# One phase ahead of the SSD scan: norm, q/k/v, xBC and attention on a shared timetable

**Trace summary.** One profiled execution on the slowest core, in us unless ns is written; L12 is line 12 of the kernel. 1 busy time (PEld: TensorE's weight loads), 2 busy tenths in 40 slices (PEclk: granted clock), 3 DMA queues, 4 the chain that ended last, 5 costly groups with the idle time before them and its releaser, 6 DMA issues.

```text
span 2783.7 us, 34525 instructions; the slowest of 8 cores (2772.9 to 2783.7 us)
## 1 busy us (share of the span) xinstructions
PE 2389.5 (86%) x11962; PEld 1124.6 (40%) x11962; DVE 1269.5 (46%) x1678; ACT 661.7 (24%) x1220; POOL 708.9 (25%) x809
## 2 busy tenths in 40 slices
PE   6676794489855579899999999999999999999793
PEld 4332452354422234344444444444444444444341
DVE  6577648857778841211111334222131222316577
ACT  3434315833344334311101120000000000002222
POOL 0435200011287830011111231211202111125233
PEclk9888896689988789999999999999999999999897
DMA  8433540034300013344444753544444444453234
GB/s 238 83 73 59 83 70 6 1 62 76 61 1 1 1 32 62 51 75 73 73 83 84 167 106 58 93 74 78 72 79 72 79 72 83 68 84 55 43 69 138
DMA packets 34152, 197.48 MB, mean 71 GB/s; under 512 B 4160, under 2 KB 6592, under 8 KB 14400
## 3 DMA queue, kind: packets, MB, share of 16 engines
q0 software_dynamic: 23904, 158.61, 34.2%
q1 hardware_dynamic: 10080, 36.68, 4.1%
HBM read 344.30 MB, written 8.39 MB: 127 GB/s over the span
## 4 chain that ended last, share of the span: by engine, by line
PE 73%; DVE 12%; issue 4%; ACT 4%; POOL 3%; DMA 3%; DVEq 1%; POOLq 0%; ACTq 0%; SPq 0%
PE pb L466 56%; PE pb L787 11%; DMA arena<-w_ple_proj 2%; DVE arena L1355 2%; DVE arena L1199 1%; DVE arena L1312 1%; DVE arena L1327 1%; POOL arena L1485 1%; PE pb L730 1%; DVE arena L1450 1%; PE pb L638 1%; DVE arena L1309 1%; DVE arena L1405 1%; POOL arena L1517 1%; DVE arena L1217 1%
## 5 line engine op out<-in xcount | busy, mean ns | idle before, releaser
L466 PE MATMUL pb<-arena 128*128 128x512 bf16 x7872 | 1745.4, 383 | 37.7 <-DVEq L433 10.1
L466 PEld LDWEIGHTS pb<-arena 128*128 128x128 bf16 x7872 | 775.4, 99 | 993.6 <-issue 97.3
L787 PE MATMUL pb<-arena 128*128 128x512 bf16 x1408 | 304.9, 379 | 6.7 <-DVE arena L1431 6.7
L1396 DVE TENSOR_TENSOR arena<-pb,arena 128x512 f32<-128x512 f32 x224 | 155.0, 692 | 225.1 <-PE pb L787 153.3
L1199 DVE SCALAR_TENSOR_TENSOR arena<-arena 128x512 f32<-128x512 f32 x264 | 234.6, 889 | 29.0 <-DVE arena L1199 0.9
L1100 ACT ACTIVATE arena<-pb 128x512 f32<-128x512 f32 x88 | 52.2, 597 | 785.5 <-DVE pb L1411 785.5
L787 PEld LDWEIGHTS pb<-arena 128*128 128x128 bf16 x1408 | 137.3, 98 | 174.3 <-issue 9.5
L1411 DVE TENSOR_TENSOR pb<-pb,arena 128x512 f32<-128x512 f32 x120 | 83.5, 697 | 241.2 <-PE pb L466 240.9
L1431 DVE TENSOR_TENSOR arena<-pb,arena 128x512 bf16<-128x512 f32 x88 | 60.9, 692 | 245.3 <-PE pb L466 241.5
L1590 POOL TENSOR_TENSOR arena<-arena 128x512 f32<-128x512 f32 x88 | 111.2, 1264 | 236.2 <-ACT arena L1100 236.2
L1581 POOL TENSOR_TENSOR arena<-arena 128x512 f32<-128x512 f32 x90 | 113.7, 1264 | 157.6 <-ACT arena L1080 156.2
(11 more groups left out here) (192 smaller groups left out, 2179.0 us busy)
## 6 DMA issues: line engine op xcount, KB each, us to landing
arena<-w_in POOLq DMA_DIRECT2D x56, 1024.0 KB, 10.3
arena<-w_gate POOLq DMA_DIRECT2D x22, 1024.0 KB, 10.1
arena<-w_up POOLq DMA_DIRECT2D x22, 1024.0 KB, 10.1
arena<-w_down POOLq DMA_DIRECT2D x20, 1024.0 KB, 9.4
arena<-xpq SPq DMA_DIRECT2D x4, 2048.0 KB, 22.0
arena<-xq SPq DMA_DIRECT2D x4, 2048.0 KB, 14.0
arena<-w_ssd_br POOLq DMA_DIRECT2D x8, 1024.0 KB, 10.2
arena<-w_o POOLq DMA_DIRECT2D x8, 1024.0 KB, 14.0
```

The costliest lines, as they stand in the source:

```text
L466: ins = e.matmul(out=bk[:, 0:MW], lhsT=wb[:, k, cb * 128:(cb + 1) * 128], rhs=src[:, k, tg * MW:(tg + 1) * MW], start=(k == 0), stop=(k == ...
L787: ins = e.matmul(out=bk[:, 0:MW], lhsT=wdn[:, k, cb * 128:(cb + 1) * 128], rhs=ACTT[:, ring + k, tg * MW:(tg + 1) * MW], start=(k == 0), s ...
L1396: e.tensor_tensor(out=hv, in0=acc.bank(key)[:, 0:MW], in1=hv, op=ALU.add).then_inc(s_acc_dve, 1)
```

**Timings so far.**

- time, median of 3 runs: 2792.34 us (2788.07 to 2917.86)
- span of the profiled execution, slowest core: 2783.7 us (all cores 2772.9 to 2783.7)
- TensorE matmul busy: 2389.5 us (86%)
- VectorE busy: 1269.5 us (46%)
- ScalarE busy: 661.7 us (24%)
- GpSimd busy: 708.9 us (25%)
- chain that ended last: PE 73%, DVE 12%, issue 4%, ACT 4%, POOL 3%, DMA 3%
- mean granted TensorE clock: 0.929

**Task.**

```python
u = rmsnorm(h, g_mix)
q, k, v, z, xbc, dt_raw, g_a, g_s = split(u @ w_in)
q, k = rope(q), rope(k)
attn = sliding_window_sink_attention(q, k, v, sinks)   # blocks of 128 queries, 256 keys
    # m = max(scores.max(-1), sink); e = exp(scores - m)
    # probs = e / (e.sum(-1) + exp(sink - m)); out = probs @ v
xbc = silu(causal_depthwise_conv(xbc, conv_w, conv_b))  # width 4, 3072 channels
xs, bm, cm = split(xbc)
dt = softplus(dt_raw + dt_bias)
y = ssd_chunked(xs, dt, -exp(a_log), bm, cm) + d_skip * xs
y = rmsnorm(y * silu(z), g_ssd)
h += (sigmoid(g_a) * (attn @ w_attn_br) + sigmoid(g_s) * (y @ w_ssd_br)) @ w_o
h += (silu(f @ w_gate) * (f @ w_up)) @ w_down           # f = rmsnorm(h)
h += sigmoid(rmsnorm(h) @ w_ple_gate) * (p @ w_ple_proj)
return rmsnorm(h)
```

**Change tried.** There is one timetable up to the scan. The own norm comes first (two quarters of 256 tokens ahead of the ticks, two beside the q projections), then q, k and v with the four quarters of the prefix norm beside them, then 44 xBC blocks (20 of the prefix, 24 of the own tokens) of 1,024 tokens, two units each. Attention is cut into 32 pieces (a block of 128 queries by 4 heads), which start every 2.6 ticks; the mask is added by a matmul with the identity, the exponentials are left unnormalised in bf16, a column of ones beside V gives their sum, and the output is divided after the product and turned back. The first tap of the convolution with its bias is on ScalarE, three taps are on VectorE, and SiLU is a tanh on ScalarE and a product on VectorE (weights and bias of the convolution are halved at the start). The convolution has three buffers, x quarters rotate through three, and the four chunks of weights of the halo columns are no longer loaded by themselves. The rotary sum moves to GpSimd, the gain and rstd product of the own norm to VectorE. PSUM in this phase is three banks for projections, one for norm sums and state, a pair for scores and two for the rest.

```diff
...
-        PT_DENSE = ([("x", n) for n in range(4 * NG)] + [("dt",)] + [("x", n) for n in range(4 * NG, 20 * NG)] + [("h", b) for b in range(20, 24)] + [("vp",)]
-                    + [("k", "p", u) for u in range(2)] + [("k", "k", u) for u in range(2 * NG)] + [("v", ti) for ti in range(NT)] + [("q", "q", u) for u in range(8 * NG)])
-        TICKS = len(PT_DENSE)
-        x_tick = {n: t for t in range(TICKS) for n in [PT_DENSE[t][1] if PT_DENSE[t][0] == "x" else None] if n is not None}
-        DT_TICK = 4 * NG
...
-        MN_TICK = {}
-        for q in range(NQ):
-            for step in range(6):
-                MN_TICK[5 + 9 * q + step] = (q, step)
...
+        QKV = ([("q", b, tg) for tg in range(NG) for b in range(8)] + [("k", b, tg) for tg in range(NG) for b in range(2)]
+               + [("v", ti, 0) for ti in range(NT)] + [("vp", 0, 0), ("kp", 0, 0), ("kp", 1, 0), ("dt", 0, 0)])
+        X0 = len(QKV)
+        CONVB = ([("p", blk) for blk in (16, 17, 0, 1, 2, 3, 4, 5, 6, 7, 18, 8, 9, 10, 11, 19, 12, 13, 14, 15)]
+                 + [("m", blk) for blk in (20, 21, 22, 23, 16, 17, 18, 19) + tuple(range(16))])
+        NPB = 20
+        NCB = len(CONVB)
+        TICKS = QKV + [("x", n, tg) for n in range(NCB) for tg in range(NG)]
+        NTK = len(TICKS)
+        ROPE = {u: r for r, u in enumerate(u for u in QKV if u[0] in ("q", "k", "kp"))}
...
+        DTP = X0 - 1
+        DTM = X0 + 54
...
+        NORM_AT = {2: 0, 3: 4, 4: 8, 5: 11, 6: 14, 7: 18}
+        SILU_OF = (6, 10, 15, 20)
+        S1_TICK = {X0 + t0 + c: (g, c) for g, t0 in enumerate((15, 23, 33, 43)) for c in range(NT)}
+        SC_TICK = {X0 + 1 + (13 * n) // 5: n for n in range(4 * NT)}
+        PT_TICK = {t + 2: n for t, n in SC_TICK.items()}
+        PV_TICK = {t + 3: n for t, n in SC_TICK.items()}
+        AT_TICK = {t + 4: n // 4 for t, n in SC_TICK.items() if n % 4 == 3}
...
+                def norm_sum(i, j):
+
+                    bk = claim(nsb, ("ps", i), "act") if j == 0 else nsb.bank(("ps", i))
+                    e.wait_ge(s_psq, 4 * i + j + 1)
+                    for kk in range(4):
+                        ins = e.matmul(out=bk[:, 0:256], lhsT=C("ones"), rhs=sqp[j % 2][:, kk, :], start=(j == 0 and kk == 0), stop=(j == 3 and kk == 3))
+                    ins.then_inc(s_ps if j == 3 else s_psm, 1)
+
+                def norm_sum_added(i):
+
+                    bk = claim(nsb, ("ps", i), "act")
+                    e.wait_ge(s_pad, 4 * (i - 4) + 4)
+                    for j in range(4):
+                        ins = e.matmul(out=bk[:, 0:256], lhsT=C("ones"), rhs=ssm[:, j, :], start=(j == 0), stop=(j == 3))
+                    ins.then_inc(s_ps, 1)
...
+                def scores(n):
+
+                    j, b, hh = n // 4, n % 4 // 2, n % 2
+                    hs = slice(hh * 64, (hh + 1) * 64)
+                    if n == 0:
+                        e.wait_ge(s_rope, len(ROPE))
+                    bk = claim(prb, ("sc", n), "act")
+                    for half in range(2):
+                        o = bk[:, half * 512:(half + 1) * 512]
+                        e.matmul(out=o, lhsT=identb, rhs=bc(maskb[0 if j else 1].unsqueeze(1), [128, 2, 256]), start=True, stop=False)
+                        for i in range(2):
+                            ins = e.matmul(out=o[:, i * 256:(i + 1) * 256], lhsT=QT[hs, b * 4 + half * 2 + i, j * 128:(j + 1) * 128],
+                                           rhs=KT[hs, b, j * 128:j * 128 + 256], start=False, stop=(i == 1))
+                    ins.then_inc(s_pair, 1)
+
+                def probs_turned(n):
+
+                    e.wait_ge(s_ex, n + 1)
+                    bk = claim(paux, ("pt", n), "act").bitcast(BF16)
+                    for kb in range(2):
+                        for i in range(4):
+                            ins = e.transpose(out=bk[:, (kb * 4 + i) * 128:(kb * 4 + i + 1) * 128], in_=attE[n % 2][:, i, kb * 128:(kb + 1) * 128], identity=identb)
+                    ins.then_inc(s_paux, 1)
...
+                def values(n):
+
+                    j, u = n // 4, n % 4
+                    if n == 0:
+                        e.wait_ge(s_vone, 1)
+                    e.wait_ge(s_paux_act, paux.freed(("pt", n)))
+                    bk = claim(paux, ("pv", n), "dve")
+                    for i in range(4):
+                        for kb in range(2):
+                            ins = e.matmul(out=bk[:, i * 65:(i + 1) * 65], lhsT=attP[n % 2][:, kb * 4 + i, :], rhs=Vt[:, j + kb, u, :], start=(kb == 0), stop=(kb == 1))
+                    ins.then_inc(s_paux, 1)
...
+                for i in range(2):
                     for j in range(4):
-                        i = 4 * q + j
-                        e.wait_ge(s_psq, i + 1)
-                        for kk in range(4):
-                            ins = e.matmul(out=bk[:, 0:256], lhsT=C("ones"), rhs=sqp[i % 2][:, kk, :], start=(j == 0 and kk == 0), stop=(j == 3 and kk == 3))
-                        ins.then_inc(s_aux if j == 3 else s_psm, 1)
-
+                        norm_sum(i, j)
...
+                for t in range(NTK):
+                    what, a, b = TICKS[t]
+                    if what == "q":
+                        e.wait_ge(s_ut, 2 * (b + 1))
+                        w, ci = early_chunk(("q", a // 2))
+                        early_proj(("q", a, b), "dve", w, a % 2, UT, b * MW, (b + 1) * MW)
+                        early_used(("q", a // 2))
+                    elif what == "k":
+                        w, ci = early_chunk(("k", 0))
+                        early_proj(("k", a, b), "dve", w, a, UT, b * MW, (b + 1) * MW)
+                        early_used(("k", 0))
...
+                        tag, blk = CONVB[a]
+                        key = ("x" + tag, blk // 2)
+                        w, ci = early_chunk(key)
+                        if blk >= 20 and b == 0:
+                            if blk == 20:
+                                e.wait_ge(s_uth, 1)
+                            chalo(blk, w)
+                        early_proj(("x", a, b), "act", w, blk % 2, UTp if tag == "p" else UT, b * MW, (b + 1) * MW)
+                        early_used(key)
                     if open_rot is not None:
-                        rot(open_rot[0], open_rot[1], 128 if open_rot[0] == "p" else MW)
-                    open_rot = (d[1], d[2]) if d[0] in ("k", "q") else None
-                    if t == DT_TICK + 2:
+                        rot(open_rot, 128 if open_rot[0] == "kp" else MW)
+                    open_rot = (what, a, b) if what in ("q", "k", "kp") else None
+                    for i in range(2, NJ):
+                        if i < 4 and NORM_AT[i] in (t, t - 1):
+                            norm_sum(i, 2 * (t - NORM_AT[i]))
+                            norm_sum(i, 2 * (t - NORM_AT[i]) + 1)
+                        if i >= 4 and t == NORM_AT[i] + 2:
+                            norm_sum_added(i)
+                    if t == DTP + 2:
                         cumulate("p", dtv_p[:, 1, :, :], 0)
-                    if MN_TICK.get(t, (0, 0))[1] == 2:
-                        q = MN_TICK[t][0]
-                        e.wait_ge(s_mss, 2 * (q + 1))
-                        bk = claim(aux, ("ms", q), "act")
-                        e.matmul(out=bk[:, 0:256], lhsT=C("ones"), rhs=ssm[q % 2], start=True, stop=True).then_inc(s_aux, 1)
+                    if t == DTM:
+                        dtproj("m", UT)
+                    if t == DTM + 2:
+                        cumulate("m", dtv_m[:, 1, :, :], 4)
                     if open_state is not None:
                         s1_state(open_state)
                     open_state = None
                     if t in S1_TICK:
                         open_state = S1_TICK[t][0] * NT + S1_TICK[t][1]
                         s1_tokens(open_state)
-                rot(open_rot[0], open_rot[1], MW)
+                    if t in SC_TICK:
+                        scores(SC_TICK[t])
+                    if t in PT_TICK:
+                        probs_turned(PT_TICK[t])
+                    if t in PV_TICK:
+                        values(PV_TICK[t])
+                    if t in AT_TICK:
+                        outputs_turned(AT_TICK[t])
...
-                def scores(j):
-                    for quad in range(4):
-                        bk = [claim(aux, ("sc", j, quad, hh), "dve") for hh in range(2)]
-                        for i4 in range(4):
-                            h = quad * 4 + i4
-                            hh = h % 2
-                            ins = e.matmul(out=bk[hh][:, (i4 // 2) * 256:(i4 // 2) * 256 + 256], lhsT=QT[hh * 64:(hh + 1) * 64, h // 2, j * 128:(j + 1) * 128],
-                                           rhs=KT[hh * 64:(hh + 1) * 64, h // 8, j * 128:j * 128 + 256], start=True, stop=True)
-                            if i4 >= 2:
...
+                ssd_main()
                 barrier(e, "pe", 2)
...
+                def first_tap(n):
```

(207 more changed lines are left out.)

874 lines of the change are left out of this document (378 added, 496 removed).

**Predicted.** Bound changes by stage: TensorE full in own xBC, idle time on the path in prefix and attention. q/k/v to 190 us, then xBC 408 plus 27 waits, ends the phase near 625 instead of 752: 2665 us, range 2622 to 2722.

**Effect.** The kernel now needs 4.4% less time.

The changed kernel takes 2667.3 us (median; 2664.6 at best) against 2788.07 us: a ratio of 0.9564, 95% interval 0.955 to 0.9578. The time lies inside the stated range, 2.3 us from the predicted one. Single cores of a chip, or a whole die, now and then run at a lower granted clock, so besides the times of each run I use the median span of die 0 in the profiled executions, 2779.5 us before and 2662.9 us after.

What follows compares the result with a forecast made beforehand.

Steps and rivals of the forecast that it cites:

- the time without projections in the prefix part: Prefix stage, old kernel: projections busy only 60 to 75% of the time; this idle time lies on the path.
- q/k/v part: After the first projection near 50 us: 20 units (69 us), about 50 us other work, 20 us waits; ends near 190.
- xBC part: 88 units (304 us), attention about 72, prefix state, dt and cumulation about 32: 408 us, plus 27 us of waits.
- the stage of 158 us without projections: Old attention stage, about 425 to 583 us, no projections; removed, its pieces sit between projections, attention taking about 72 us.
- 27 of waits: xBC part: 27 us added for in-order waits through one pair bank and two auxiliary banks.
- VectorE below TensorE: xBC part: taps 238 us, attention some 60, state 30; VectorE at about 330 us stays below TensorE.
- the predicted way to a slower kernel: TensorE waits behind VectorE's taps and ScalarE's tanh; xBC projections at half rate, kernel 2840 us; chance of slower 0.02.
- SSD and what follows stay.: Behind the phase ending near 625 us: SSD and everything after it keep their time.

**Why the prediction was right, and what it had not seen.**

**The cause.** The kernel is faster because TensorE waits less ahead of the scan. Its work there stayed nearly the same (525 us busy before, 530 us now) and its idle time fell from 172 to 48 us. Runs divide this in two. With attention left out of both kernels, the new one is still 75 us shorter; attention itself costs 99 us now and cost 140 us before, which is the other 42 us. So about two thirds of the gain of 117 us is not attention's.

**The larger part, which the prediction left without a cause.** The prediction named the time without projections in the prefix part as idle time on the path, and was right to count on its going. Its "60 to 75%" for the share of projections there fits the two stretches it had picked; from 100 to 320 us the share was 58%, and with all other matmuls TensorE was busy 68%. It did not say why TensorE waited. The norm of the core's own tokens ran there beside the convolution, with its adds and products on GpSimd. With that norm left out the old kernel took 2727.1 us instead of 2787.2, its first stage was 58 us shorter, and TensorE's idle time in it fell from 87 to 39 us. Of these 48 us, 31 are TensorE's waits for the norm's own sums from GpSimd. Most of the others lie ahead of products that wait for VectorE, and there the traces show a neighbour: three steps of the convolution on VectorE took 2.46 us alone and 4.4 to 6.3 us where GpSimd's sums or products of the norm ran beside them. The Trainium skill, "SBUF — State Buffer", section "Who interferes with whom", says that a VectorE instruction with two SBUF inputs contends with a GpSimd instruction that reads SBUF, and not with one that only writes it. The traces agree: the step reads two SBUF operands, GpSimd's norm work reads SBUF, and three steps beside one of the fills that stood in for it (which only write) took 2.46 us.

How much of the 48 us is this contention and how much is only the order of the waits is not shown. Placing the state product a tick later in the old kernel gained 6 us, although TensorE had waited 35 us ahead of it, so that wait was not a matter of one tick; but this does not tell contention from a VectorE or GpSimd that is simply full. Nor is it shown what took away the other 39 us, which stay in the old kernel without its own norm: the new kernel also has a wider convolution step, the first tap on ScalarE and other distances between its ticks. Its q/k/v part, where the norms now lie, has 21 us of idle time, and there VectorE's product of the norm (128x256) took 671 ns in the mean, against 476 ns before GpSimd joined; its xBC part has 3 us of idle time with attention left out.

**The smaller part, attention.** The prediction said that the stage of 158 us without projections would shrink to about 72 us of TensorE's work between projections. The 158 us were too large a size: removing the stage's body from the old kernel saved 140 us, and the own dt, which is in the hole too, stayed. The 72 us were nearly right. The xBC part is 91 us shorter with the pieces removed from the new kernel, of which 68 us are TensorE's work and 23 us are waits, and the whole kernel is 99 us shorter. The pieces are no lighter by themselves: placed behind the projections they cost 205 us at a clock of 0.51.

**q/k/v part.** Forecast: first projection near 50 us, end near 190. Measured: 48.7 and 196.4, a length of 148 instead of 140 us. The waits (21 us) were nearly the 20 assumed; TensorE was busy 126 us instead of 119.

**xBC part.** Forecast 435 us: 304 us of projections, 72 of attention, 32 of state, dt and cumulation, 27 of waits. Measured 430 us (196.4 to 626.5), with TensorE busy 404 us and idle 26. With attention left out it was busy 335 us, which leaves 31 us beside the projections. Every term of this sum held within 5 us.

**VectorE below TensorE.** Forecast about 330 us, from 1.35 us for a 1024-wide step; measured 315 of 420 us, with 1284 ns. The convolution took less than forecast (223 us instead of 238) and the work on the pieces more (74 instead of 60; it was not halved, as the old stage and the own dt behind it took 122 us of VectorE). 31 us more of VectorE's work there, by the first tap put back, left core 0 at 2659.6 us (2665.8 without it) and the median of die 0 between 0 and 10 us higher, depending on the execution. So VectorE does not set the pace, and the predicted way to a slower kernel, TensorE waiting behind VectorE's taps, stayed shut: for the exponentials of the pieces TensorE waited 14 us in all (line and what it waited for, us, times, longest).

```profile
PE pair L610 <- ACT arena L968: 7.9, 7, 1.9
PE pb L622 <- ACT arena L970: 6.1, 6, 1.4
```

**"SSD and what follows stay."** This step missed. The stretch from the last own projection to the first of z grew from 252.3 to 261.1 us. At its start the uncovered last convolution block is twice as wide (steps of 1.29 instead of 0.76 us) and GpSimd sends weights ahead of the first decay; that places 4.5 us. The phase's end was forecast at 625 us and came at 626.5 us, so of the forecast 127 us the phase gave 125.5 and this slip took 9 back: 117 us on die 0, 121 us by the medians. That the kernel's time still came within 2.3 us of the forecast is in part luck: the forecast was counted from 2792 us, and the kernel before measured 2788 us beside the new one, which gives back 4 of the missing 6 us; and the q/k/v part, 8 us too long, and the xBC part, 5 us too short, mostly cancel.

**What to carry to other kernels.**

When a stage leaves TensorE waiting, look at two things: what the waits are for, by name, and whether VectorE's steady instruction takes longer there than in another stage. Look at its median and its longest, not the mean alone: here the mean of 1109 ns hid a median of 752 ns and steps of up to 2939 ns beside GpSimd. Leaving that neighbour's work out was worth 60 us in the old kernel; what of this a new place for it keeps has to be measured. A latency-bound chain is best put between projections in pieces, with a few ticks between its steps: the same pieces cost 99 us there and 205 us alone. Leaving one part out of both kernels tells how a gain divides, and a wait by name is not yet a gain: TensorE waited 35 us ahead of the state product, and placing that product a tick later gained 6.

**What the runs showed of the hardware.**

With the attention pieces alone behind the projections, TensorE's granted clock fell and stayed low although it was busy most of the time. The fall from 1.00 to 0.50, the level of 1.2 GHz, came in an idle gap of 9.6 us ahead of the second piece; then followed 175 us with 110.9 us busy at a granted clock of 0.51 and idle gaps of at most 1.9 us. The mask matmul of 128x512 took 593 ns there and 384 ns between projections. The Trainium skill, "TensorE: Matmul & The Clock Gate", section "HAM oscillation — how this bites in real kernels", tells of a kernel whose TensorE is throttled again in every wait for data between two bursts of matmuls. The trace agrees for the fall, which came in such a wait; why the clock stayed low between the short gaps behind it, no run here separates.

Two VectorE instructions met GpSimd work that reads SBUF and took longer: three steps of 128x512 in fp32 4.4 to 6.3 us instead of 2.46, and the norm's product of 128x256 up to 1.9 us instead of 0.48. Beside a fill, which only writes, the three steps took 2.46 us.
